# First attention with stationary values, probabilities weighted before their transposes, and a transposed result

## What was changed

The reciprocal of the softmax sum times the gate now multiplies the exponentials, ahead of the transposes, instead of the three results behind the value products. With that the branches can be added up in one PSUM bank. The values become the stationary operand, one head of the pair in columns 0 to 63 and the other in columns 64 to 127, and the probabilities move; the result is features by tokens, as mixT wants it, and one copy takes it there. The head norm follows in that layout: ScalarE squares, TensorE sums over each head's 64 features, and the reciprocals are spread over features by TensorE. The order of the heads in `w_out` and `out_norm_w` is changed on the host to match. In the later feed-forward part two counting semaphores become one.

```diff
@@ -641,8 +639,9 @@
                 nc.scalar.activation(PTw, ps[:, 4:6, 0:384], ACT.Copy).then_inc(a_Pw, 1)
             act.wait_ge(a_done, PAIRS)
             act.dma_start(ctx_in, A["ctx"].rearrange("(t p) d -> p t d", p=P)).then_inc(context_in, 16)
+            nc.scalar.activation(sq, mixT[:, 0:4, :].rearrange("p k t -> p (k t)"), ACT.Square).then_inc(at_n, 1)
             act.wait_ge(head_ss, 5)
-            nc.scalar.activation(sd24[:, 0:16], SS[:, 0:16], ACT.Sqrt, scale=1.0 / HD, bias=epsc).then_inc(head_sd, 1)
+            nc.scalar.activation(sd24[:, 0:16], ps[:, 1, 0:16], ACT.Sqrt, scale=1.0 / HD, bias=epsc).then_inc(head_sd, 1)
             act.wait_ge(ada_ev, 5)
             act.wait_ge(col_tr, 1)
             nc.scalar.activation(modrow[:, 0:256], modrow[:, 2048:2304], ACT.Copy)
...
@@ -1056,24 +1054,37 @@
                 nc.vector.tensor_reduce(nM[:, :, 2, 0], L[:, 2:4, 0:256], AX.X, ALU.max, negate=True)
                 nc.vector.tensor_reduce(nM[:, :, 2, 1], L[:, 2:4, 256:384], AX.X, ALU.max, negate=True).then_inc(a_M, 1)
 
+            SMf = SM.rearrange("p h b j -> p h (b j)")
+
+            def weights(u, b):
+
+                dve.wait_ge(a_E, 2 * u + b + 1)
+                c = (slice(0, 4), slice(4, 6))[b]
+                link(ts(COf[:, :, c], SMf[:, :, c], 1e-30, None, ALU.max))
+                link(nc.vector.reciprocal(COf[:, :, c], COf[:, :, c]))
+                dve.wait_ge(win_act, 7)
+                link(tt(COf[:, :, c], COf[:, :, c], G4[:, :, u, c], ALU.mult))
+                h2 = slice(2 * b, 2 * b + 2)
+                if b == 0:
+                    tt(split(L[:, h2, C1:TABW]), split(L[:, h2, C1:TABW]),
+                       CO[:, :, 0, :].unsqueeze(3).to_broadcast([P, 2, 2, NC]), ALU.mult)
+                for ii, (lo, hi) in enumerate([(0, 256), (256, 384)]):
+                    last = tt(L[:, h2, lo:hi], L[:, h2, lo:hi],
+                              CO[:, :, 1 + b, ii].unsqueeze(2).to_broadcast([P, 2, hi - lo]), ALU.mult)
+                last.then_inc(a_W, 1)
+
             def probabilities(u):
 
+                weights(u, 0)
+                weights(u, 1)
                 dve.wait_ge(a_T, 2 * u + 1)
                 nc.vector.tensor_copy(PTs[:, :, 0:384], ps[:, 2:4, 0:384])
                 nc.vector.tensor_copy(PTs[0:47, :, 384:512], ps[0:47, 2:4, 384:512]).then_inc(a_Ps, 1)
-                dve.wait_ge(a_E, 2 * u + 2)
-                link(ts(CO, SM, 1e-30, None, ALU.max))
-                link(nc.vector.reciprocal(CO, CO))
-                dve.wait_ge(win_act, 7)
-                link(tt(COf, COf, G4[:, :, u, :], ALU.mult))
 
             def combined(u):
 
                 dve.wait_ge(a_O, u + 1)
-                link(tt(Ot.rearrange("p h b j d -> p h (b j) d"), ps[:, 6:8, 0:384].rearrange("p h (c d) -> p h c d", d=HD),
-                        COf.unsqueeze(3).to_broadcast([P, 2, 6, HD]), ALU.mult))
-                link(tt(Ot[:, :, 0], Ot[:, :, 0], Ot[:, :, 1], ALU.add))
-                tt(attn5[:, :, :, u, :], Ot[:, :, 0], Ot[:, :, 2], ALU.add).then_inc(a_done, 1)
+                nc.vector.tensor_copy(mixT[:, u, :], ps[:, 6 + u % 2, 0:T]).then_inc(a_done, 1)
 
             def ada_half(n):
 
...
@@ -1107,17 +1118,12 @@
             columns(0, 4, 8, 0, 2)
             columns(1, 0, 8, 2, 3)
 
-            dve.wait_ge(a_done, PAIRS)
-            at3 = attn.rearrange("p j h d -> p (j h) d")
-            sqa = zone[:, 0:1024].rearrange("p (h d) -> p h d", d=HD)
-            link(tt(sqa, at3, at3, ALU.mult))
-            nc.vector.tensor_reduce(SS[:, 0:16], sqa, AX.X, ALU.add).then_inc(head_ss, 1)
             dve.wait_ge(head_sd, 5)
-            link(nc.vector.reciprocal(RS[:, 0:16], sd24[:, 0:16]))
-            tt(at3, at3, RS[:, 0:16].unsqueeze(2).to_broadcast([P, 16, HD]), ALU.mult).then_inc(at_n, 1)
+            nc.vector.reciprocal(RS[:, 0:16], sd24[:, 0:16]).then_inc(at_n, 1)
             dve.wait_ge(at_tr, 1)
             for j in range(4):
-                last = ts(mixT[:, j, :], ps[:, 2 + j // 2, (j % 2) * T:(j % 2 + 1) * T], V("outn")[:, j:j + 1], None, ALU.mult)
+                last = stt(mixT[:, j, :], mixT[:, j, :], V("outn")[:, j:j + 1], ps[:, 2 + j // 2, (j % 2) * T:(j % 2 + 1) * T],
+                           ALU.mult, ALU.mult)
             last.then_inc(at_mix, 1)
             nc.vector.memset(Ye[:, 0:256], 0.0).then_inc(at_mix, 1)
             dve.wait_ge(col_ev, 3)
...
@@ -1754,10 +1760,10 @@
                     last.then_inc((a_s, a_w)[b], 1)
 
             def transposes(u, b):
-                pe.wait_ge(a_E, 2 * u + b + 1)
+                pe.wait_ge(a_W, 2 * u + b + 1)
                 for h in range(2):
                     for c in range(3):
-                        last = tr(ps[:, 2 + 2 * b + h, c * P:(c + 1) * P], L[:, 2 * b + h, c * P:(c + 1) * P], ident)
+                        last = tr(ps[:, 2 + 2 * b + h, (c + 1) % 3 * P:((c + 1) % 3 + 1) * P], L[:, 2 * b + h, c * P:(c + 1) * P], ident)
                     if b == 0:
                         last = tr(ps[0:47, 2 + h, 384:512], L[:, h, C1:C1 + 47], ident)
                 last.then_inc(a_T, 1)
...
@@ -1765,17 +1771,20 @@
             def values(u):
                 pe.wait_ge(a_Ps, u + 1)
                 pe.wait_ge(a_Pw, u + 1)
-                if u:
-                    pe.wait_ge(a_done, u)
-                for h in range(2):
-                    o = lambda b, ii: ps[:, 6 + h, (2 * b + ii) * HD:(2 * b + ii + 1) * HD]
-                    for ii in range(2):
-                        mm(o(0, ii), PTs[0:47, h, 384:512], vc[0:47, ii, h, :], start=True, stop=True)
-                    for b, (PT, kv) in enumerate(((PTs, ksv), (PTw, kwg))):
-                        vv = [kv[:, t, P + h * HD:P + (h + 1) * HD] for t in range(NT)]
-                        mm(o(1 + b, 0), PT[:, h, 0:P], vv[0], start=True, stop=False)
-                        mm(o(1 + b, 0), PT[:, h, P:2 * P], vv[1], start=False, stop=True)
-                        last = mm(o(1 + b, 1), PT[:, h, 2 * P:3 * P], vv[0], start=True, stop=True)
+                if u > 1:
+                    pe.wait_ge(a_done, u - 1)
+                v_of = lambda kv, t, h: kv[:, t, P + h * HD:P + (h + 1) * HD]
+                for n, (PT, kv) in enumerate(((PTs, ksv), (PTw, kwg))):
+                    for h in range(2):
+                        mm(ps[64 * h:64 * h + 64, 6 + u % 2, 0:T], v_of(kv, 0, h), PT[:, h, 0:T], start=(n == 0), stop=False,
+                           skip_group_check=True)
+                    for h in range(2):
+                        mm(ps[64 * h:64 * h + 64, 6 + u % 2, P:T], v_of(kv, 1, h), PT[:, h, T:T + P], start=False, stop=False,
+                           skip_group_check=True)
+                for ii in range(2):
+                    for h in range(2):
+                        last = mm(ps[64 * h:64 * h + 64, 6 + u % 2, (1 - ii) * P:(2 - ii) * P], vc[0:47, ii, h, :],
+                                  PTs[0:47, h, 384:512], start=False, stop=True, skip_group_check=True)
                 last.then_inc(a_O, 1)
 
             ada = lambda n: ada_chunk(RL0 + n, 0, n % NS, 1)
...
@@ -1826,13 +1835,20 @@
             pe.wait_ge(a_done, PAIRS)
             pe.wait_ge(col_ev, 3)
             pe.wait_ge(at_n, 1)
-            a2 = attn.rearrange("p j h d -> p j (h d)")
-            for j in range(4):
+            for u in range(PAIRS):
                 for t in range(NT):
-                    last = tr(ps[:, 2 + j // 2, (j % 2) * T + t * P:(j % 2) * T + (t + 1) * P],
-                              a2[:, 1 - t, j * P:(j + 1) * P], ident)
+                    last = mm(ps[:, 1, 8 * t + 2 * u:8 * t + 2 * u + 2], sq[:, u * T + t * P:u * T + (t + 1) * P],
+                              C("bd")[:, 0:P:HD], start=True, stop=True)
+            last.then_inc(head_ss, 1)
+            project_out(RO, mixT, 4, range(4, KD), True, (1,))
+            pe.wait_ge(at_n, 2)
+            for u in range(PAIRS):
+                for t in range(NT):
+                    for h in range(2):
+                        n = 8 * t + 2 * u + h
+                        last = mm(ps[64 * h:64 * h + 64, 2 + u // 2, (u % 2) * T + t * P:(u % 2) * T + (t + 1) * P],
+                                  RS[:, n:n + 1].to_broadcast([P, HD]), ident, start=True, stop=True)
             last.then_inc(at_tr, 1)
-            project_out(RO, mixT, 4, range(4, KD), True, (1,))
             pe.wait_ge(at_mix, 1)
             project_out(RO, mixT, 4, range(4), False, parts=(0,))
             pe.wait_ge(mod_ready, 2)
...
@@ -2274,9 +2290,11 @@
     col = lambda v: np.reshape(v, (-1, P)).T
     con, conb, oh = constants()
     conb[:, CONB["ada1"][0]:CONB["ada1"][1]] = col(a["ada_b_2"][1])
+    by_pair = lambda v: np.concatenate([v[:512].reshape(2, PAIRS, HD, -1).swapaxes(0, 1).reshape(512, -1),
+                                        v[512:].reshape(512, -1)])
     kn = a["k_norm_w"][0]
     vec = np.concatenate([
```

(21 more changed lines are left out.)

## The program it belongs to

```python
def masked_softmax(logits, mask):
    ...
    e = jnp.where(mask, jnp.exp(lf - m), 0.0)
    return e / jnp.maximum(jnp.sum(e, axis=-1, keepdims=True), 1e-30)
...
        o_cmp = jnp.einsum('bghqn,bngd->bqghd', p_cmp.astype(v_cmp.dtype), v_cmp)
...
        o_slc = jnp.einsum('bghqk,bgqkd->bqghd', p_s.astype(vs.dtype), vs)
...
        o_win = jnp.einsum('bghqk,bkgd->bqghd', p_w.astype(vw.dtype), vw)

        out = gb[..., 0:1] * o_cmp + gb[..., 1:2] * o_slc + gb[..., 2:3] * o_win
...
        mix = jnp.concatenate([o_attn, y_conv], axis=-1).reshape(b, s, N_MIX_GROUPS, HEAD_DIM)
        mix = rms_norm(mix, out_norm_w[l].reshape(N_MIX_GROUPS, HEAD_DIM)).reshape(b, s, D_MIX)
        x = x + g1 * (mix @ w_out[l])
```

## Baseline

| | us |
|---|---|
| median of 3 runs | 1696.31 |
| lowest, highest run | 1693.08, 1702.47 |
| profiled execution, its time | 1698.9 |
| its span in the trace | 1697.1 |
| PE busy | 1355.3 (80%) |
| DVE busy | 633.7 (37%) |
| ACT busy | 284.9 (17%) |
| transfers of the main queue, share of 16 engines | 82.4% |

### One profiled run, no edit

How to read it: one execution, slowest core, us unless ns; L and a number is a source line. 1 busy time by engine, 2 the same in 40 slices (tenths; PEclk the granted TensorE clock), 3 DMA queues, 4 the chain that set the end, 5 groups by cost and what they waited for, 6 DMA issues and landing times.

```text
span 1697.1 us, 23467 instructions
## 1 busy us (share of the span) xinstructions
PE 1355.3 (80%) x9991; PEld 837.9 (49%) x9991; DVE 633.7 (37%) x1109; ACT 284.9 (17%) x540; POOL 5.0 (0%) x10
## 2 busy tenths in 40 slices
PE   6898998676567666766665776577999999999997
PEld 4797854322122212221221222122767999989997
DVE  2557653501011100110010111003667878775555
ACT  2013320100000000000000000001343433443432
POOL 1000000000000000000000000000000000000000
PEclk8999999988788788777888888878999999999999
DMA  9989969899999999999999999999305887735451
GB/s 400 361 335 426 426 229 398 368 432 430 431 432 431 432 430 432 432 431 432 430 432 432 431 433 430 431 432 391 149 2 218 345 331 294 285 137 187 185 196 52
DMA packets 48563, 590.08 MB, mean 348 GB/s; under 512 B 5580, under 2 KB 8044, under 8 KB 9848
## 3 DMA queue, kind: packets, MB, share of 16 engines
q1 hardware_dynamic: 44912, 583.91, 82.4%
q10 hardware_dynamic: 3592, 5.31, 0.9%
HBM read 586.58 MB, written 2.62 MB: 347 GB/s over the span
## 4 chain that ended last, share of the span: by engine, by line
DMA 50%; PE 44%; DVE 4%; ACT 1%; issue 1%; SPq 0%; DVEq 0%; ACTq 0%
DMA ring<-in_w 46%; PE ps L2132 5%; PE ps L2127 5%; PE ps L2128 5%; PE ps L1638 4%; PE ps L1929 3%; PE ps L1950 3%; PE ps L1817 2%; PE ps L2141 2%; PE ps L2142 2%; PE ps L2143 2%; DMA ring<-in_w_in 2%; DMA ring<-in_w_ada 2%; PE ps L1568 2%; PE ps L2081 1%
## 5 line engine op out<-in xcount | busy, mean ns | idle before, releaser
L1929 PE MATMUL ps<-ring,mixT 128*32 128x512 f32 x2016 | 296.5, 723 | 160.2 <-DMA ring<-in_w 158.8
L1950 PE MATMUL ps<-ring,arena 128*32 128x512 f32 x1024 | 172.9, 810 | 115.6 <-DMA ring<-in_w 106.7
L1929 PEld LDWEIGHTS ps<-ring,mixT 128*32 128x32 f32 x2016 | 61.4, 120 | 370.7 <-issue 191.7
L858 DVE TENSOR_TENSOR ring_parts<-ring,ring_parts 128x1024 fp32r<-128x1024 f32 (+3 forms) x119 | 189.7, 1625 | 73.3 <-ACT ring_parts L793 72.9
L1234 DVE TENSOR_TENSOR arena<-arena,ps 128x512 f32<-128x512 f32 x16 | 11.0, 688 | 486.2 <-PE ps L1929 486.2
L2127 PE MATMUL ps<-mixT_parts,ring_parts 128*128 128x256 f32 x704 | 169.6, 281 | 0.6 <-issue 0.3
L2128 PE MATMUL ps<-mixT_parts,ring_parts 128*128 128x256 f32 x704 | 169.4, 281 | 0.0
L793 ACT ACTIVATE ring_parts<-ring 128x1024 fp32r<-128x1024 f32 x126 | 124.1, 1050 | 152.8 <-DMA ring<-in_f 152.8
L1950 PEld LDWEIGHTS ps<-ring,arena 128*32 128x32 f32 x1024 | 33.0, 130 | 236.0 <-DMA ring<-in_w 153.1
L681 ACT ACTIVATE arena<-ps 128x512 f32<-128x512 f32 x16 | 9.6, 597 | 819.0 <-PE ps L1929 819.0
L2127 PEld LDWEIGHTS ps<-mixT_parts,ring_parts 128*128 128x128 f32 x704 | 133.2, 189 | 2.1 <-issue 0.7
(11 more groups left out here) (393 smaller groups left out, 1465.4 us busy)
## 6 DMA issues: line engine op xcount, KB each, us to landing
ring<-in_w SPq DMA_DIRECT2D x190, 2048.0 KB, 25.8
ring<-in_f SPq DMA_DIRECT2D x22, 2048.0 KB, 7.7
ring<-in_w_ada SPq DMA_DIRECT2D x12, 2048.0 KB, 14.3
ring<-in_ada_w SPq DMA_DIRECT2D x12, 2048.0 KB, 15.2
ring<-in_f SPq DMA_DIRECT2D x22, 1024.0 KB, 7.0
modrow<-in_adaT SPq DMA_DIRECT2D x12, 1024.0 KB, 8.9
arena<-in_adaT SPq DMA_DIRECT2D x12, 1024.0 KB, 9.7
ring<-in_w_in SPq DMA_DIRECT2D x5, 2048.0 KB, 19.0
```

Source lines behind the costliest of these rows:

```text
L858: return tt(out.bitcast(F32R), v, hi, ALU.subtract)
L1929: last = mm(ps[rows[u], j, :], XeT[:, 2 * m + k, rows[u]], w[:, u, k * FE:(k + 1) * FE], start=(m == 0 and k == 0), stop=(m == 3 and k == 1))
L1950: last = mm(ps[rows[u], m, :], heT[:, k, rows[u]], w[:, u, m * 512:(m + 1) * 512], start=(k == 0), stop=(k == FE // P - 1))
```

## Timing with the edit

Run time went up by 0.72%.

The changed kernel takes 1710.29 us (median of 4 runs, 1709.17 to 1710.45) against 1697.36 us of the kernel before in the same comparison (median of 4, 1693.08 to 1702.47). The ratio is 1.0072, with a 95% interval of 1.0048 to 1.0097: about 12 us slower, with 8 to 16 us in the interval. The profiled execution after took 1709.17 us, with a span of 1707.4 us.

What follows compares the result with a forecast made beforehand. The prediction took TensorE as busy nearly all the time, with transfers idle behind a full ring, so its delays reach the end. Attention +6, value products -2 and tail +5.5 gave about +9 us, so 1705 us, range 1697 to 1712.

Steps and rivals of the forecast that it cites:

- The delay of the attention and of the output projection: Up to the output projection: any delay holds back the ring's release, the expert stream and the end, about one to one.
- The attention up to the last value products, 6 us later: Between exponentials and transposes: the weighting now in series makes each pair about 1.5 us later, 6 us in all.
- The guess that the first two pairs lose most: In the attention: long reciprocals and other modulation work in the same queue delay the first two pairs most; no separate size.
- Shorter value products, 2 us gained once: TensorE's value products: 32 records shrink to 24; only the last pair's gain is on the path, -2 us.
- The forecast of 1.4 to 2.6 us: Value products after the change: 24 records, two column tiles side by side, take 1.4 to 2.6 us.
- the 3.5 us that it set for the products before: Value products before the change: 32 records at 0.11 us each, 3.5 us.
- The tail, 5.5 us: After the value products: 0.87 us of transposes become sums (1.75) and spreading (1.8 to 3.5), plus about 2 us wait; +5.5.
- The rival way: Between pairs: TensorE alone sets the pace, all four value products gain 2 us, weighting hides; -8 + 5.5, about 1693 us.

Runs made afterwards that it cites:

- the four experimental kernels: Changed kernel, in order: weighting left out, 1697.76 us; useless matmuls in TensorE's waits, 1703.99; attention's head norm left out, 1705.95; weighting and head norm left out, 1690.85.

## Afterwards

### Why the prediction was right in the outcome and wrong in one term

The change made the kernel slower by 12.9 us, 1697.4 to 1710.3 us, ratio 1.0072 (1.0048 to 1.0097). Slower was forecast, at 1705 us with a range of 1697 to 1712, but with a chance of only 0.52 for slower by over 0.5% and 0.42 for no more than 0.5% either way.

The main cause is the weighting of the probabilities between the exponentials and the transposes. Without it, all else as changed, the kernel took 1697.8 us, level with the kernel before. It costs in two ways. VectorE's multiplies are now a link of the chain, and TensorE waits for them in every pair, 13.7 us in all against one wait of 3.0 us before. Behind such a wait TensorE runs at a lower granted clock: 0.66, 0.87, 0.83 and 0.83 in four of the 10 us stretches of the attention, which are means over time at 1.2 and at 2.4 GHz. With useless matmuls put into the waits the clock stayed at 1.00, the attention fell from 68.3 to 62.0 us and the kernel from 1710.3 to 1704.0 us, although each pair's transposes still stood behind the same multiplies. So about half of the 12.5 us is the slower clock and the rest the multiplies in series; the split is not exact, since up to 2.0 of the 6.3 us lie in the first pair, where the kernel before waited 3.0 us and ran slow as well.

Point by point:

- The delay of the attention and of the output projection goes through to the end about one to one. Right. The prediction argued this from the transfers that idle with a full ring. From the first gather of the experts to the end of the span, the kernel before, the changed one and the four experimental kernels need 1438.1 to 1441.3 us; they differ ahead of that point. By the chain the changed kernel reaches that point 13.1 us later (268.91 against 255.78 us). Attention and tail (from the last value product to the end of the projection) together took 12.9 us more than before in the changed kernel's trace, and its median is 12.9 us higher; in the four experimental kernels they took 0.2, 6.6, 8.1 and -6.2 us more, and the medians differ by 0.2, 6.4, 8.4 and -6.7 us. The 2 to 3 us by which the kernel before is longer behind that point, in its one traced execution, do not show in the medians, and so neither does a gain from the two semaphores that became one in the later feed-forward part.
- The attention up to the last value products, 6 us later. This is the step that failed: it was 11.7 us (from first score to the start of the last value products 54.5 us before, 66.2 after). The sum held the extra operations, about 1.5 us a pair, and put what the new waits do to TensorE's work behind them at nothing. In the trace a pair lost 2.6 to 3.5 us. Of the 11.7 us, 6.4 came back when TensorE was kept busy, 2.0 of them in the first pair (whose first transposes took 0.90 us already in the kernel before) and 1.4 to 1.6 in each other; the remaining 5.3 us are near the 6 that were forecast for the multiplies in series. The guess that the first two pairs lose most held for the first one alone (3.5, 2.7, 2.6 and 2.8 us).
- Shorter value products, 2 us gained once. Right: the last pair's went from 4.28 us (206.00 to 210.28) to 2.10 us (217.89 to 219.99). The forecast of 1.4 to 2.6 us for two column tiles side by side held; the 3.5 us that it set for the products before was low, since it priced their records at 0.11 us, as transposes, and they took 0.13. In the changed kernel two matmuls of 256 moving columns, one in each half of the array's columns, took 0.43 us together (218.76 us, four records). One alone would take about as long, an estimate from the output projection, whose eight matmuls of 512 columns take 6.93 us. The Trainium skill, page "TensorE: Matmul & The Clock Gate", section "Packing small matmuls — row/col tiling", says that small matmuls at different tile positions of the array can run concurrently. This trace agrees: all twelve, 2,048 moving columns, would take about 3.5 us one after the other by the same estimate, and took 2.10.
- The tail, 5.5 us. Too much by 2: the stretch from the last value product to the end of the projection grew by 3.4 us (33.0 to 36.4). Its new parts measure 1.68 us of sums, 1.92 of spreading, which was forecast at 1.8 to 3.5, and 1.73 of wait, less 0.87 of transposes, so 4.5 us. Another 1.4 us came back because the twelve transposes and the first projection part ahead of them ran at a granted clock of 1.00 and not, as before, in a stretch of 0.83 (1.46 and 6.87 us against 2.56 and 7.18), and 0.4 us went to the projection parts in between (14.10 against 13.73). The chain of before, from the last value products on:

```profile
206.00 0.63 PE ps L1773 x4
...
210.28 2.56 PE ps L1575 x12
212.84 7.18 PE ps L1817 x16
```

- The rival way, TensorE alone setting the pace with the weighting hidden under the modulation chunks, did not happen: the chunk that could have covered it was finished about 3 us before the weighting in the second, third and fourth pair.

A wait on one engine was costed as its own length. On TensorE it also made the next microseconds slower, and most of an error of 6 us in a term of 6 us came from there. That the total still came within 5 us is in part luck, as the tail was 2 us too high. Where both the weighting and the head norm were left out, the kernel took 1690.9 us, ratio 0.9965 (0.9946 to 0.9984), about 7 us faster than before. That is a bound on what the rest of the change could gain and not a price of it, since that kernel also leaves out work which the kernel before does.

Open: whether the useful modulation chunks can be placed so that one stands in each wait was not tried, and neither was a weighting cut by head, so that the first head's transposes start earlier.

### What to carry to other kernels

Here a scale that was moved from behind a product to ahead of it, where the operand had to be transposed first, moved from slack into the chain and cost 12.5 us. Before counting saved operations, look at which engine waits for the step in its new place. When a change opens waits on TensorE that were not there, take the durations of the work behind them from rows in which it had just been waiting (here 0.90 us against 0.55 for three transposes, 2.4 to 2.6 against 1.88 us for a chunk), not from rows of a busy stretch. If such a wait can't be avoided, try putting work into it that lengthens nothing: 25 useless matmuls made this kernel 6.3 us faster.

### What the runs showed of the hardware

Waits of 2.8 to 5.1 us on TensorE, once in each pair of about 16 us, were followed by slower work: three transposes in 0.90 us instead of 0.55, a chunk in 2.37 to 2.57 us (2.88 in the first pair) instead of 1.88, and a granted clock of 0.66 to 0.87 in stretches of 10 us. In stretches of 1 us the clock behind such a wait reads 0.50, the level of 1.2 GHz (195 to 197 us in the third pair), and 1.00 again from 198 us. With matmuls filling the same waits down to 0.4 to 0.7 us, the granted clock read 1.00 in every stretch from 150 to 220 us; with the weighting left out, waits of 0.9 to 1.0 us in the second to fourth pair left it at 1.00 too.

The Trainium skill, page "TensorE: Matmul & The Clock Gate", section "HAM oscillation — how this bites in real kernels", describes a kernel in which each wait for data sends the engine back to the cold clock so that every next burst starts cold. In the changed kernel's trace that is so, with VectorE in the place of the transfers: every pair's first transposes came slow (0.90 us in all four), and none of them did with the waits filled (0.55 us). It is not so in each trace: with the head norm left out, two of the four waits, 2.78 us each, were followed by transposes at full speed (0.55 us), and the clock fell only during the chunk behind them (3.37 and 3.23 us).

Nor does each fall stand behind a long wait. In the kernel before the clock read 0.50 from 210 to 213 us, as the last value products ended, although TensorE had not paused for more than 0.95 us in the 15 us before; twelve transposes took 2.56 us there. In the five kernels with the new value products, behind the same pause of 0.95 us, they took 1.46 us. What made the difference no run shows.
